# The second pass over a layer's head pairs starts with the pair whose query weights are still loaded

### Which function is being tuned?

```python
def one(xb):                                   # 128 tokens
    q = (xb @ w_q).reshape(PEER_BLOCK, PEER_HEADS, 2, PEER_DHALF)   # w_q: 1024 x 2048
    s = jnp.einsum('bhcd,hcnd->bhcn', q, sk)
    sv, si = lax.top_k(s, PEER_TOPK)
    ...
    eid = jnp.take_along_axis(cid, fi, axis=-1)
    g = jax.nn.softmax(fv, axis=-1)
    hpre = jnp.einsum('bd,bhkd->bhk', xb, u_tab[eid])
    a = (jax.nn.gelu(hpre, approximate=False) * g)
    return jnp.einsum('bhk,bhkd->bd', a, v_tab[eid])                # sum over heads and k
```

### Which lines change?

The order of pairs in a layer was 0, 1, 2, 3, 0, 1, 2, 3; it is now 0, 1, 2, 3, 3, 0, 1, 2. The fifth load of query weights in each layer is left out, since `WQ` holds that pair from the fourth; its keys are still loaded. The semaphore `wq_in`, which rises by 16 for each transfer, is waited for at the value that `wq_by` gives. Nothing else differs.

```diff
+PAIR_ORDER = (0, 1, 2, 3, 3, 0, 1, 2)
...
+def wq_by(n):
+
+    return 16 * (2 * (n + 1) - (n + 4) // 8)
...
             def load_pair(n):
 
-                layer, m = n // 8, n % 4
+                layer, m = n // 8, PAIR_ORDER[n % 8]
                 if n > 0:
                     sp.wait_ge(turned_q, 58 if n == 13 else turned_before(2 * n - 1, 2))
                 if n > 1:
                     sp.wait_ge(sc_ready, LAST_USE[2 * n - 3] + 1)
                 wq = io["peer_wq"][layer].rearrange("(k p) n -> p k n", p=P)
-                sp.dma_start(WQ, wq[:, :, 4 * P * m:4 * P * (m + 1)]).then_inc(wq_in, 16)
+                if n % 8 != 4:
+                    sp.dma_start(WQ, wq[:, :, 4 * P * m:4 * P * (m + 1)]).then_inc(wq_in, 16)
                 sp.dma_start(KEYS[:, n % 2, :, :], io["keys"][layer][:, 4 * m:4 * m + 4, :]).then_inc(wq_in, 16)
...
                 if 0 in parts:
-                    pe.wait_ge(wq_in, 32 * (q // 2 + 1))
+                    pe.wait_ge(wq_in, wq_by(q // 2))
                     pe.wait_ge(turned_q_copied, copied)
```

### Where does the old version spend its time?

The page is one execution under the profiler, slowest core; times in us unless marked ns, Lnnn a source line. Parts: engine busy times, 40 slices in busy tenths (PEclk is TensorE's granted clock), DMA queues, the critical chain, the costliest instruction groups (busy, mean ns, idle before and its releaser), DMA issues.

```text
span 3438.4 us, 29178 instructions
## 1 busy us (share of the span) xinstructions
PE 2765.8 (80%) x7825; PEld 1310.0 (38%) x7825; DVE 2370.8 (69%) x5394; ACT 940.8 (27%) x2220; POOL 2307.6 (67%) x2331
## 2 busy tenths in 40 slices
PE   1597899967779888787787899887987878788776
PEld 1554443333335434333343445443343324333222
DVE  6836677767777776667777778767776666666663
ACT  4322222212232343212233225322222222222221
POOL 1116777767777677667777767677777677677774
PEclk9798999989889999998999999999999999999999
DMA  3348999999999999999999999999999999999997
GB/s 51 68 174 327 408 409 403 408 398 395 401 409 403 401 386 405 409 409 407 402 401 409 401 386 403 396 409 408 402 399 408 408 410 408 401 409 409 403 405 268
DMA packets 366817, 1290.96 MB, mean 375 GB/s; under 512 B 41832, under 2 KB 45544, under 8 KB 365432
## 3 DMA queue, kind: packets, MB, share of 16 engines
q0 software_dynamic: 331776, 1208.11, 89.1%
q1 hardware_dynamic: 34880, 80.99, 7.3%
HBM read 1283.21 MB, written 3.83 MB: 374 GB/s over the span
## 4 chain that ended last, share of the span: by engine, by line
DMA 33%; POOL 25%; PE 23%; issue 12%; DVE 4%; ACT 2%; SPq 1%; DVEq 0%; ACTq 0%; POOLq 0%
DMA arena<-in_peer_u,eid 16%; DMA arena<-in_peer_v,eid 15%; PE ps L1789 14%; POOL arena L2081 13%; POOL arena L2068 12%; PE ps L1718 2%; PE ps L1746 2%; DMA arena<-in_x 1%; PE ps L1894 1%; DVE arena L693 1%; DVE arena L1014 1%; PE ps L1846 1%; SPq L597 1%; DVE arena L984 1%; PE ps L1668 0%
## 5 line engine op out<-in xcount | busy, mean ns | idle before, releaser
L1789 PE MATMUL ps<-arena 128*128 128x512 f32 x4068 | 2054.9, 634 | 502.0 <-DMA arena<-in_peer_v,eid 357.0
L984 DVE CUSTOM_DVE_ANT_0 arena<-arena,ps 128x1024 f32<-128x1024 f32 x1058 | 1290.9, 1220 | 850.2 <-DMA arena<-in_peer_u,eid 834.4
L2081 POOL DMA_INDIRECT arena<-in_peer_v,eid x1152 | 1140.9, 990 | 517.5 <-issue 278.2
L2068 POOL DMA_INDIRECT arena<-in_peer_u,eid x1152 | 1139.4, 989 | 489.9 <-issue 304.0
L1789 PEld LDWEIGHTS ps<-arena 128*128 128x128 f32 x4068 | 756.1, 199 | 1535.0 <-issue 1079.4
L1366 ACT ACTIVATE arena<-ident,av 128x128 f32<-128x128 f32 x889 | 333.0, 397 | 858.5 <-PE ps L1789 766.9
L1746 PE MATMUL ps<-arena 128*128 128x256 f32 (+2 forms) x1088 | 288.2, 396 | 7.2 <-issue 2.7
L1746 PEld LDWEIGHTS ps<-arena 128*128 128x128 f32 x1088 | 204.0, 200 | 151.8 <-issue 123.2
L1006 DVE SCALAR_TENSOR_TENSOR arena<-arena,av 128x1024 f32<-128x1024 f32 x135 | 173.6, 1286 | 23.0 <-DMA arena<-in_peer_v,eid 17.4
L1337 ACT COPY arena<-ps 128x256 f32<-128x256 f32 x72 | 26.8, 373 | 495.9 <-PE ps L1774 495.9
L1718 PE MATMUL ps<-arena 128*128 128x512 f32 (+1 forms) x320 | 154.3, 603 | 0.8 <-ACT arena L566 0.8
(11 more groups left out here) (215 smaller groups left out, 1873.0 us busy)
## 6 DMA issues: line engine op xcount, KB each, us to landing
arena<-in_peer_wq SPq DMA_DIRECT2D x16, 2048.0 KB, 18.9
arena<-in_peer_u,eid POOLq DMA_INDIRECT x1152, 11.1
arena<-in_peer_v,eid POOLq DMA_INDIRECT x1152, 11.1
arena<-in_w_glu SPq DMA_DIRECT2D x2, 4096.0 KB, 13.9
arena<-in_w_q SPq DMA_DIRECT2D x2, 4096.0 KB, 32.1
arena<-in_w_o SPq DMA_DIRECT2D x2, 4096.0 KB, 26.1
arena<-in_keys SPq DMA_DIRECT2D x16, 256.0 KB, 20.8
arena<-in_x SPq DMA_DIRECT2D x10, 256.0 KB, 19.9
```

The costliest lines, as they stand in the source:

```text
L984: dve.tensor_tensor_reduce(UROWS[:, g % RING, :], UROWS[:, g % RING, :], x, 1.0, 0.0, ALU.mult, ALU.add, hp[:, j % 2, k:k + 1]).then_inc(d ...
L1789: mm = pe.matmul(ps[:, half, :], DIAG[:, (PE_DONE[j] + i) % 4, :], VROWS[:, g % RING, half * 512:(half + 1) * 512], start=(s.first and i = ...
L2068: pool.indirect_dma_start(UROWS[:, g % RING, :], None, io[f"peer_u{SLOT[j].layer}"], bass.IndirectOffsetOnAxis(ap=eid[:, j % 4, k:k + 1], ...
L2081: pool.indirect_dma_start(VROWS[:, g % RING, :], None, io[f"peer_v{SLOT[j].layer}"], bass.IndirectOffsetOnAxis(ap=eid[:, j % 4, k:k + 1], ...
```

### How long did it take before?

| | before |
|---|---|
| median of 3 runs | 3443.28 us (3442.04 to 3449.44) |
| the profiled execution | 3440.18 us, span 3438.4 us |
| PE busy | 2765.8 us (80%) |
| DVE busy | 2370.8 us (69%) |
| POOL busy | 2307.6 us (67%) |
| ACT busy | 940.8 us (27%) |
| moved by DMA | 1290.96 MB, mean 375 GB/s |
| of it gathers | 1208.11 MB, 89.1% of the 16 engines' span |
| of it loads and stores | 80.99 MB, 7.3% |
| chain that ended last | DMA 33%, POOL 25%, PE 23%, issue 12% |

### What was predicted before the run?

Transfers on full DMA engines were taken as the bound; two omitted loads give 10.4 to 11.1 us, less about half a microsecond: 3443.3 less 10.3 is 3433.0 us, between 3428 and 3438.

### Faster or slower?

Run time stayed within half a per cent, down by 0.32%.

The changed kernel took 3431.52 us in the median of 9 runs (3424.08 to 3437.83), the kernel before 3442.04 us in the median of 9 (3438.48 to 3449.44): 10.5 us less. The ratio is 0.9968, with a 95% interval from 0.9955 to 0.9980, which is 7 to 15.5 us. In the series of the experiments the kernel before was timed 24 times, with a median of 3442.22 us; one of those executions, at 9276.51 us, and one at 8508.26 us of the kernel with a copy aside stand far outside all others and are left out of the ratios.

A forecast was written before the change was run, and what follows sets the result against it.

The forecast's parts named there:

- What bounds the kernel: In both stretches holding a removed load, transfers bound: DMA engines full at 1.02, 402 to 403 GB/s; other engines have gaps.
- The price of a load: At each omitted load, 2.097 MB saves 5.2 us by rate or 5.6 us by queue; two give 10.4 to 11.1 us.
- No wait becomes stricter: At the start of a second pass, first queries need the keys alone, so can only be ready earlier; no size given.
- The order of the pairs: In each group, the new order of four pairs changes only which rows are gathered when; no time counted for it.
- Kept to the end: Behind both omitted loads, freed DMA time passes to queued gathers and lasts to the end; 10.4 to 11.1 us before deduction.
- The half microsecond taken off: Where PE or POOL briefly hold back the gathers, part of the gain may be lost: about half a microsecond.
- The way to slower: In the later stretch PE's clock falls to 0.86; about 18 us not hidden, ending at 3451 us; slower, chance 0.04.

### Why was the prediction right?

**The main cause** of the 10.5 us (3442.04 to 3431.52 us, ratio 0.9968, interval 0.9955 to 0.9980) is the time of two loads of 2.097 MB on DMA engines that stay full behind them: their busy share is 1.00 to 1.03 in every stretch of 300 us from 400 to 3400 us, before and after. Three measurements show it. With the two loads left out and the order of pairs as before (so that other experts were chosen, with as many rows gathered), the kernel took 3431.23 us; with the new order and all loads made, 3440.87 us, as long as before; and with the loads out but the same bytes copied aside, waited for by no engine before the end, 3441.88 us, also as long as before.

- **What bounds the kernel.** The forecast took the transfers as the bound, from a DMA share of 1.02 at 402 to 403 GB/s in the two stretches that hold the omitted loads (700 to 1000 and 2200 to 2500 us). It held: behind the change the share was still 1.02 at 401 to 403 GB/s, and it stayed 1.02 in these stretches with 14 of 16 loads of query weights taken out, where the kernel took 3371.53 us. By the Trainium skill, "DMA: Bandwidth & Descriptors", section "Issuing engines are not separate DMA queues", transfers started by SP and by POOL run interleaved on the same 16 engines; the traces agree: where SP's queue moved 2.10 MB less, from 2200 to 2500 us, POOL's gathers moved 2.10 MB more (115.60 for 113.50).
- **The price of a load.** The forecast was 5.2 us by the rate and 5.6 us by the queue's share of time. The trace shows steps of 4.9 and 5.2 us at the two omitted loads, and 12 further loads left out gave 60.0 us, 5.0 us each. So the rate was the better measure: 2.097 MB at 402 GB/s is 5.2 us. The queue's packet time (4.8% of 3000 us for 54.28 MB) came out 8 to 14% above what a load was worth; the shares of all queues add up to 102%, so it is not a share of elapsed time. The whole forecast, 3433.0 us, lies 1.5 us above the measured 3431.52; 1.2 of these are the base, 3443.28 us in its first three executions and 3442.04 in nine. That the forecast gain of 10.3 us and the measured 10.5 agree so closely is partly luck, with an interval of 7 to 15.5 us.
- **No wait becomes stricter, none mattered.** The first queries of a second pass no longer need weights to land, and the forecast put the gain on bytes and not on a wait. The copy aside shows it: the queries needed no new weights and the gain was gone too. The trace of the kernel before has no such wait either: these queries start 111 and 93 us behind the issue of their loads, which land within 29.9 us.
- **The order of the pairs.** The forecast gave it nothing; with the new order alone and all loads made, the ratio was 1.000 (0.9991 to 1.0009). PE was busy for 13.7 us less after the change (2765.8 to 2752.1 us), but that isn't the gain: with the same bytes copied aside it was busy for 2751.4 us, and the kernel took as long as before.
- **Kept to the end.** The lead over the kernel before was 5.57 us in the trace behind the first omitted load, 9.97 us behind the second and 9.89 us at the last stores. Between the two it was not constant: at single marks it was as little as 3.2 us (2140.09 for 2143.30 us) and came back. Only its value over long distances is the gain.
- **The half microsecond taken off** for moments in which PE or POOL hold back the gathers can't be seen: the total of 10.5 us has an interval of 7 to 15.5 us, so these runs neither confirm nor refute it.
- **The way to slower** was that the granted clock of PE in the later stretch, 2200 to 2500 us, falls from 0.97 to 0.86. It read 0.95 where it had been 0.97, with PE busy 264.02 us where it had been 263.32, and this cost nothing that shows: the DMA share there stayed 1.02, at 403 GB/s.

### What carries over to other kernels?

Where the DMA engines are full through a stretch and stay full behind it, price a transfer that is taken out at its size over the rate of that stretch, even if no engine ever waited for it. Here that was 5 us for 2 MB, on average over 14 loads spread over the run. Look then for operands that a loop throws away and loads again at its turn: running the second pass from the pair where the first ended cost nothing here (3440.87 us with all loads still made). To tell bytes from waits, put the bytes back as a copy that nothing waits for.

### What did the runs show that was not expected?

- The chain that ended last is a poor guide to this bound. In the changed kernel it gives DMA 32%, POOL 28% and PE 20%, and with 14 loads out POOL (31%) stands ahead of DMA (28%); yet the DMA engines were full, and the time still fell by 5.0 us a load. Its shares also scatter between kernels of equal time: 25% for POOL and 23% for PE in the kernel before, 28% and 20% with only the order changed. A likely reason, not tested by itself: in the chain of the kernel before, POOL stands with runs of gathers issued about 1.24 us apart (906.69, 907.93 and 909.17 us), between transfers of 10 to 14 us each, so that the chain counts the issue as work of POOL although the engines behind it are full.
- The attention weights (4096 KB), which come right behind the first omitted load, are loaded twice in the run. The slower of the two took 40.2 us to land before, 26.1 us with the load ahead of them left out, and 39.8 us with the copy aside in its place. The copy aside brought back the late landing and the lost 10 us together, so it can't tell the two apart. What can: in none of these traces does an engine wait for these weights to land, and the second omitted load, which has no such weights behind it, was worth as much (5.2 us) as the first (4.9 us). So the earlier landing was not the gain.
- A copy from HBM to HBM of 2.097 MB cost the kernel about what the load of it into SBUF had cost (3441.88 us with two copies, 3442.22 with two loads, ratio 0.9993 to 1.0011), although it wrote HBM besides: the page of its profile counts 8.03 MB written instead of 3.83.
